# A gated streaming-encoder block on eight cores: memory's statistics moved between the gate strips, five weight slots, and the first strips' products by parts

## The chip, the cores and the metric

One Trainium2 chip, all eight of its cores. Each core computes 256 of the 2048 tokens, with a halo of 64 tokens ahead of them, and reads all weights itself; the cores do not talk to one another. The metric is the device time in microseconds of the slowest core. "Granted clock" is the share of TensorE's full clock that the chip allowed.

## What is computed

The block is one layer, in float32:

```
h = rmsnorm(x)                              # 2048 x 1024
q_a, k_a, v_a, z_b, q_m = split(h @ w_in)   # 1536 columns
o_a = sliding_window_attention(rope(q_a), rope(k_a), v_a, sinks)
o_b = spatial_gating(gelu(z_b))             # layer norm, 128 x 128 mix
k_m, v_m = split(rmsnorm(mem) @ w_mem_kv)   # 256 memory tokens
o_m = cross_attention(q_m, k_m, v_m)
g = sigmoid(h @ w_gate + b_gate)            # 3 x 1024 gates
x = x + (g0 * (o_a @ wb_a) + g1 * (o_b @ wb_b) + g2 * (o_m @ wb_m)) @ w_out
x = x + relu(rmsnorm(x) @ w1)**2 @ w2       # 4096 wide
out = rmsnorm(x)
```

## The kernel before

The weights are cut into strips of 128 x 1024 numbers (512 KB). The strips are numbered in the order of the work: 0 to 3 are keys and queries and come with x (`XW`), 4 is the last of the queries, 5 the values, 6 and 7 the gelu branch's u, 8 and 9 its z by token, 10 and 11 the memory queries q_m, 12 and 13 memory's values V by token, 14 and 15 memory's keys K, 16 to 39 the 24 gate strips, then branch, output and feed-forward strips.

Every float32 product is made from three products of a high and a low part (`product`, L227): W_hi x H_hi, W_hi x H_lo, W_lo x H_hi, 8 chunks of 128 rows, so 24 matmuls a strip. Each strip goes through four hands. SP loads it into one of four RAW buffers (`load`, L192), once DVE is done with the strip four before. ACT copies it to `W_hi` (`split_hi`, L551, L557), once PE is done with the strip that held the slot. DVE subtracts to get `W_lo` (`split_lo`, L799, L804). PE multiplies. There are four W slots, and DVE makes the low half three strips ahead (`LO_AHEAD`). Each engine's program is a list written out by hand, with semaphore waits, and is carried out in that order; a wait holds up everything behind it on its engine.

Beside the strips, ACT and DVE do the small work in between:

- x's row statistics: DVE folds squares, PE sums over partitions (`token_stat`, L285), POOL takes the power -0.5, DVE copies it into rows (`rows_of`, L809, `x_rows`), PE turns them (`spread`, L274), ACT copies the result to `x_rstd_bc`, by which DVE evicts (`evict`, L862), first v_raw (strip 5), then u. Strip 7 uses the bank of strip 5.
- the rotary angles: DVE reduces them in two parts (`angles`, L868 to L883), ACT takes SIN, the absolute value and COS (L636 to L639), DVE scales both (`scale_angles`, L887, L888) and rotates keys (`turn_keys`) and queries in three steps (`turn_queries`, L902, L904, L907). The first scores (`swa_scores`, L356) need the third.
- memory: `memT` arrives in two halves in `mem_x`. ACT squares it (`mem_squares`, L597) and makes M_hi chunk by chunk (`mem_hi`, L566); DVE makes M_lo (`mem_low`, L815) and folds the squares (`mem_fold`, L846). PE needs M_lo chunk k for step k of the by-token strips 12 and 13 (`by_token`, L254 to L271). Before those strips it sums the squares over the partitions (L336), which waits for the last fold. DVE evicts V (`evict_tokens`) and K (L967) once POOL's power and, for K, its spread are there.

In the gate strips, slot g of each engine handles gate strip 16 + g, and attention is laid between them by `ATTEND`: chunk n's scores stand ahead of gate strip 3n + ATTEND on PE, its exponentials on ACT and its row maxima on DVE in the same slot.

## Time and profile before

| | us |
|---|---|
| median of 3 runs (384.29 to 384.87) | 384.3 |
| the profiled execution | 384.56 |
| its span, slowest core (core 6) | 382.7 |
| the other cores' spans | 378.1 to 381.5 |
| PE busy on core 6 | 368.9 (96%) |
| PE weight loads busy | 331.1 (87%) |
| DVE busy | 269.9 (71%) |
| ACT busy | 211.9 (55%) |
| POOL busy | 26.2 (7%) |
| read from memory | 66.72 MB |

Time in the profile counts from the first instruction of the core shown. PE's matmuls are pipelined: one starts 0.12 us after the one before while the row gives it 0.28 us, so progress is read from starts. The same holds for DVE and ACT to a lesser degree, where the next operation may start 0.1 us before the row of the one before ends. A row gives start, duration, engine, line, operation, output and inputs, and in brackets the idle time before it and what ended it.

### The profile page before, as it was taken

What the parts mean: (1) busy time and instruction counts of PE and PEld (TensorE: products, weight loads), DVE (VectorE), ACT (ScalarE), POOL (GpSimd) and SP (SyncE); (2) the same over time, 40 slices, a digit from 0 to 9 for tenths busy, and PEclk for the clock granted to TensorE, in tenths of its full rate; (3) what the DMA queues carried; (4) which work ended last, traced back from release to release, by engine and by line L of the source; (5) the groups of instructions that cost most, each with busy time, mean ns of one, the idle gap of its engine ahead of it and who ended that gap; (6) DMA issues with size and microseconds to landing.
All of it is one profiled execution on the core that took longest, in us unless ns stands there. A gap on an engine that the chain in (4) does not pass through costs nothing.

```text
span 382.7 us, 6071 instructions; the slowest of 8 cores (378.1 to 382.7 us)
## 1 busy us (share of the span) xinstructions
PE 368.9 (96%) x2369; PEld 331.1 (87%) x2369; DVE 269.9 (71%) x407; ACT 211.9 (55%) x366; POOL 26.2 (7%) x37
## 2 busy tenths in 40 slices
PE   8999779999999999999999999999999999999993
PEld 6999778999999999997888888888888888888882
DVE  2985699778788745999988774488555884388653
ACT  4964853865765654354666764466435654365531
POOL 0050020000200000652000000000000000000000
PEclk9999989999999999999999999999999999999998
DMA  7979745354534355444685677456764666645503
GB/s 198 312 237 266 282 148 184 117 163 163 166 120 156 113 166 179 151 164 147 197 259 173 185 215 218 150 182 172 253 205 127 199 184 245 188 138 195 168 2 110
DMA packets 19500, 68.85 MB, mean 180 GB/s; under 512 B 2256, under 2 KB 2384, under 8 KB 19472
## 3 DMA queue, kind: packets, MB, share of 16 engines
q1 hardware_dynamic: 19008, 67.51, 55.9%
q0 software_dynamic: 320, 0.69, 0.6%
q8 instruction: 19, 0.31, 0.3%
q10 hardware_dynamic: 144, 0.26, 0.2%
q14 instruction: 9, 0.07, 0.1%
HBM read 66.72 MB, written 1.05 MB: 177 GB/s over the span
## 4 chain that ended last, share of the span: by engine, by line
PE 77%; DMA 8%; DVE 5%; issue 4%; POOL 3%; ACT 2%; SPq 1%; POOLq 0%; DVEq 0%; ACTq 0%
PE PS L460 19%; PE PS L461 9%; PE PS L231 7%; PE PS L529 7%; PE PS L531 7%; PE PS L530 7%; PE PS L232 7%; PE PS L233 7%; DMA mem_x<-memT 4%; DMA RAW<-weights 4%; POOL z_raw L1255 1%; PE PS L274 1%; DVE W_lo L804 1%; POOL z_raw L1253 1%; SPq L201 1%
## 5 line engine op out<-in xcount | busy, mean ns | idle before, releaser
L804 DVE TENSOR_TENSOR W_lo<-RAW,W_hi 128x1024 fp32r<-128x1024 f32 x116 | 144.6, 1248 | 38.4 <-ACT W_hi L557 38.1
L557 ACT ACTIVATE W_hi<-RAW 128x1024 fp32r<-128x1024 f32 x116 | 122.3, 1056 | 81.0 <-PE PS L531 43.0
L460 PE MATMUL PS<-H,W_hi 128*128 128x512 f32 x256 | 90.7, 399 | 0.0
L461 PE MATMUL PS<-H,W_lo 128*128 128x256 f32 x256 | 72.0, 281 | 0.0
L231 PE MATMUL PS<-H,W_hi 128*128 128x256 f32 (+1 forms) x240 | 69.9, 291 | 1.7 <-DVE W_lo L804 1.7
L232 PE MATMUL PS<-H,W_hi 128*128 128x256 f32 (+1 forms) x240 | 68.2, 284 | 0.0
L233 PE MATMUL PS<-H,W_lo 128*128 128x256 f32 (+1 forms) x240 | 68.1, 284 | 0.0
L460 PEld LDWEIGHTS PS<-H,W_hi 128*128 128x128 f32 x256 | 48.2, 188 | 11.8
L231 PEld LDWEIGHTS PS<-H,W_hi 128*128 128x128 f32 x240 | 46.0, 191 | 4.8 <-issue 4.2
L461 PEld LDWEIGHTS PS<-H,W_lo 128*128 128x128 f32 x256 | 48.4, 189 | 0.1
L232 PEld LDWEIGHTS PS<-H,W_hi 128*128 128x128 f32 x240 | 46.0, 192 | 0.0
L233 PEld LDWEIGHTS PS<-H,W_lo 128*128 128x128 f32 x240 | 46.0, 192 | 0.0
L1161 DVE TENSOR_TENSOR XW<-PS,XW 128x256 f32<-128x256 f32 x32 | 13.6, 424 | 25.0 <-ACT XW L766 25.0
L766 ACT ACTIVATE XW<-PS 128x256 f32<-128x256 f32 x32 | 12.2, 382 | 31.8 <-PE PS L461 31.6
L529 PE MATMUL PS<-W_hi,O_hi 128*128 128x512 f32 x64 | 25.0, 390 | 0.0
L529 PE MATMUL PS<-W_hi,M 128*128 128x512 f32 x64 | 25.0, 390 | 0.0
L530 PE MATMUL PS<-W_lo,O_hi 128*128 128x512 f32 x64 | 25.0, 390 | 0.0
L530 PE MATMUL PS<-W_lo,M 128*128 128x512 f32 x64 | 24.9, 390 | 0.0
L531 PE MATMUL PS<-W_hi,M 128*128 128x512 f32 x64 | 24.9, 389 | 0.0
L531 PE MATMUL PS<-W_hi,O_lo 128*128 128x512 f32 x64 | 24.9, 389 | 0.0
L460 PE MATMUL PS<-M,W_hi 128*128 128x512 f32 x64 | 23.1, 404 | 0.6 <-DVE W_lo L804 0.4
L1223 POOL TENSOR_TENSOR st<-st,mh 128x1 f32<-128x1 f32 (+2 forms) x6 | 6.4, 1062 | 226.1 <-DVE st L1200 201.6
(188 smaller groups left out, 615.7 us busy)
## 6 DMA issues: line engine op xcount, KB each, us to landing
RAW<-weights SPq DMA_DIRECT2D x116, 512.0 KB, 4.2
XW<-xw SPq DMA_DIRECT2D x7, 416.0 KB, 9.0
mem_x<-memT SPq DMA_DIRECT2D x2, 512.0 KB, 12.6
yT<-G SPq DMA_DIRECT2D x3, 256.0 KB, 2.8
C<-small SPq DMA_DIRECT2D x1, 640.0 KB, 12.3
XW<-XW POOLq DMA_DIRECT2D x4, 128.0 KB, 9.9
mem_x<-gfin SPq DMA_DIRECT2D x1, 512.0 KB, 6.8
XW<-xw SPq DMA_DIRECT2D x1, 448.0 KB, 4.0
```

What stands on the lines that cost most here:

```text
L231: pe.matmul(out, wh, hi, start=start, stop=False, skip_group_check=shared)
L232: pe.matmul(out, wh, lo, start=False, stop=False, skip_group_check=shared)
L233: return pe.matmul(out, wl, hi, start=False, stop=stop, skip_group_check=shared)
L460: pe.matmul(out, wh, src[:, k, :, :].rearrange("p v t -> p (v t)"), start=start, stop=False)
L461: return pe.matmul(out[:, 0:T], wl, src[:, k, 0, :], start=False, stop=stop)
L529: pe.matmul(acc(half, t), hi[:, tokens], wh[:, cols], start=begin, stop=False)
L530: pe.matmul(acc(half, t), hi[:, tokens], wl[:, cols], start=False, stop=False)
L531: last = pe.matmul(acc(half, t), lo[:, tokens], wh[:, cols], start=False, stop=end)
L557: act.activation(W_hi[s % W_SLOTS][:], RAW[s % RAW_SLOTS][:], ACT.Copy).then_inc(sig["w_hi"], 1)
L766: act.activation(low_side[i % 2], bank((i + 2) % 3, T, T), ACT.Copy).then_inc(sig["low_side"], 1)
L804: dve.tensor_tensor(lo[:], raw, f32(hi[:]), ALU.subtract).then_inc(sig["w_lo"], 1)
L1161: dve.tensor_tensor(summed[i % 2], bank((i + 2) % 3, T), low_side[i % 2], ALU.add).then_inc(sig["ff1_evicted"], 1)
```

## The change

It has these parts:

1. `W_SLOTS` 5 instead of 4, and with it `LO_AHEAD` 4: ACT may fill a slot while PE is four strips back, and DVE's low half of strip s + 4, not s + 3, stands in slot s of its list.
2. In `first_strips` the four products of one kind stand together (all high x high, then high x low, then low x high), each kind with the wait for its own part only.
3. Memory's squares, folds, column sum, power, rows and spread move back; PE has the column sum ahead of gate strip 1 and the spread ahead of gate strip 3. M_hi moves behind strip 11's split (chunks 0 to 3) and strip 13's (4 to 7); M_lo behind the low halves of strips 13 (0 to 3), 14 (4, 5) and 15 (6, 7). K's two strips share bank 6, and K and V are evicted in gate slots 6 and 8 (`evict_keys` like `evict_values`, times `mem_rstd_bc`).
4. Key and query rotations move one strip or more back, the last two into gate slots 0 and 1, and `ATTEND` is 2, so attention starts two gate strips later.
5. The load of `small` (`C`, 640 KB) moves from ahead of strip 14 to ahead of strip 26, and the memset on it into `layer_norm_rest`.
6. Buffers are shared: x_rows, mem_rows and ff_rows lie in probsT, turns in KM.

```diff
-ATTEND = 0
+ATTEND = 2
...
-RAW_SLOTS, W_SLOTS = 4, 4
+RAW_SLOTS, W_SLOTS = 4, 5
 WARM = 7
 LO_AHEAD = W_SLOTS - 1
...
+        ff_rows, mem_rows, turns = probsT, probsT[:, 3 * P:5 * P], KM[:, 0:TH]
+        x_rows, x_rstd_bc = probsT[:, 0:3 * P], sb("x_rstd_bc", [P, TH])
...
-                if s == 14:
+                if s == 26:
                     sp.dma_start(C[:], small[:, :]).then_inc(rest_loaded, 16)
                 load(s)
...
-                    j = k // 2
-                    pe.wait_ge(sig["half_lo"], k + 1)
-                    pe.wait_ge(sig["h_ready"], k + 1)
-                    for i in range(TOGETHER):
-                        w = slice((k % 2 * TOGETHER + i) * P, (k % 2 * TOGETHER + i + 1) * P)
-                        t = slice(k * TH + (HALO if i else 0), (k + 1) * TH)
-                        out = bank(i, T if i else TH)
-                        pe.matmul(out, W_hi[j][:, w], H_hi[:, t], start=k == 0, stop=False)
-                        pe.matmul(out, W_hi[j][:, w], H_lo[:, t], start=False, stop=False)
-                        last = pe.matmul(out, W_lo[j][:, w], H_hi[:, t], start=False, stop=k == KC - 1)
+                    for weights_at, src, ready in ((W_hi, H_hi, "half_hi"), (W_hi, H_lo, "h_ready"), (W_lo, H_hi, "half_lo")):
+                        pe.wait_ge(sig[ready], k + 1)
+                        for i in range(TOGETHER):
+                            w = slice((k % 2 * TOGETHER + i) * P, (k % 2 * TOGETHER + i + 1) * P)
+                            t = slice(k * TH + (HALO if i else 0), (k + 1) * TH)
+                            first, last_one = k == 0 and ready == "half_hi", k == KC - 1 and ready == "half_lo"
+                            last = pe.matmul(bank(i, T if i else TH), weights_at[k // 2][:, w], src[:, t], start=first, stop=last_one)
...
-            pe.wait_ge(sig["mem_sum"], 3)
-            pe.wait_ge(sig["x_rstd_ready"], 1)
-            token_stat(mem_sq, bank(2), (0, P), sig["mem_stat"])
             pe.wait_ge(sig["v_copied"], 1)
             for j in range(2):
                 by_token(MEM0 + j, j, bank(5), M_both, MEM, 0, sig["mem_ready"])
-            pe.wait_ge(sig["mem_rows_ready"], 1)
-            pe.wait_ge(sig["act_evicted"], 4)
-            spread(mem_rows, bank(3), (0, P), sig["mem_spread"])
-            for s in range(MEM0 + 2, GATE0):
-                bank_free(s)
-                strip(s, bank(s % 2, MEM), M_both, MEM, 0, MEM)
+            for j in range(2):
+                strip(MEM0 + 2 + j, bank(6, MEM, j * MEM), M_both, MEM, 0, MEM)
...
+                if g == 1:
+                    pe.wait_ge(sig["mem_sum"], 3)
+                    pe.wait_ge(sig["act_evicted"], 5)
+                    token_stat(mem_sq, bank(4), (0, P), sig["mem_stat"])
+                if g == 3:
+                    pe.wait_ge(sig["mem_rows_ready"], 1)
+                    pe.wait_ge(sig["mem_ms"], 1)
+                    spread(mem_rows, bank(4), (0, P), sig["mem_spread"])
...
-                act.wait_ge(sig["strip_done"], s - W_SLOTS + 1)
+                if s >= W_SLOTS:
+                    act.wait_ge(sig["strip_done"], s - W_SLOTS + 1)
...
             act.activation(x_rstd_bc[:], bank(2, TH), ACT.Copy).then_inc(sig["x_rstd_ready"], 1)
             split_hi(9)
-            for j in range(2):
-                mem_squares(j)
-            for k in range(3):
-                mem_hi(k)
             split_hi(10)
-            for j in range(2, 4):
-                mem_squares(j)
-            for k in range(3, 6):
-                mem_hi(k)
             split_hi(11)
             act.wait_ge(sig["v_turned"], 1)
             act.activation(v_tok[:], bank(5), ACT.Copy).then_inc(sig["v_copied"], 1)
-            for k in range(6, KC):
+            for k in range(4):
                 mem_hi(k)
             split_hi(12)
...
             split_hi(13)
+            for k in range(4, KC):
+                mem_hi(k)
             split_hi(14)
             evict_qm(0)
+            for j in range(2):
+                mem_squares(j)
             split_hi(15)
             evict_qm(1)
-            act.wait_ge(sig["mem_stat"], 1)
-            mean_square(bank(2, MT), ST_MEM_MS, MT, sig["mem_ms"])
-            split_hi(16)
-            split_hi(17)
-            act.wait_ge(sig["mem_spread"], 1)
-            act.activation(mem_rstd_bc[:], bank(3, MEM), ACT.Copy).then_inc(sig["mem_rstd_ready"], 1)
-            split_hi(18)
-            split_hi(19)
+            for j in range(2, 4):
+                mem_squares(j)
+            for s in range(16, GATE0 + W_SLOTS):
+                split_hi(s)
             act.wait_ge(sig["hb_ready"], 1)
...
+                if g == 0:
+                    act.wait_ge(sig["mem_stat"], 1)
+                    mean_square(bank(4, MT), ST_MEM_MS, MT, sig["mem_ms"])
+                if g == 2:
+                    act.wait_ge(sig["mem_spread"], 1)
+                    act.activation(mem_rstd_bc[:], bank(4, MEM), ACT.Copy).then_inc(sig["mem_rstd_ready"], 1)
...
                 split_lo(s + LO_AHEAD)
-                if s == Z_S + 1:
-                    for i in range(3):
-                        mem_fold(i)
                 if s in (U_S, Z_S):
                     angles(0 if s == U_S else 1)
+                if s == Z_S + 1:
+                    for k in range(4):
+                        mem_low(k)
                 if s == QM_S:
                     scale_angles()
-                if s == QM_S + 1:
+                if s in (QM_S, QM_S + 1):
+                    for k in range(4 + 2 * (s - QM_S), 6 + 2 * (s - QM_S)):
+                        mem_low(k)
+            for j in range(MEM_STRIPS):
+                split_lo(MEM0 + j + LO_AHEAD)
+                if j == 0:
+                    mem_fold(0)
+                if j == 1:
+                    mem_fold(1)
+                    mem_fold(2)
+                if j == 2:
                     turn_keys()
-                if s in (U_S + 1, Z_S + 1, QM_S):
-                    first = (U_S + 1, Z_S + 1, QM_S).index(s) * 3
-                    for k in range(first, min(first + 3, KC)):
-                        mem_low(k)
-                if s == MEM0 - 1:
-                    rows_of(mem_rows, ST_MEM_RSTD, MT, sig["mem_rstd"], sig["mem_rows_ready"])
-            for j in range(MEM_STRIPS):
-                if j == 0:
-                    dve.wait_ge(sig["strip_done"], MEM0 + 1)
-                elif j == 1:
-                    evict_tokens(MEM0, VM, bank(5), ST_MEM_RSTD)
-                else:
-                    if j == 2:
-                        dve.wait_ge(sig["mem_rstd_ready"], 1)
-                    evict(MEM0 + j, KM[:, (j - 2) * MEM:(j - 1) * MEM], bank((MEM0 + j) % 2, MEM), mem_rstd_bc[:])
-                split_lo(MEM0 + j + LO_AHEAD)
-                if j < 3:
-                    turn_queries(j)
-
-            dve.wait_ge(rest_loaded, 16)
-            dve.memset(col(C_WS, 4 * P)[CH:P, :].rearrange("p (g i) -> p g i", i=P)[:, :, 0:CH], 0.0)\
-               .then_inc(sig["setup"], 1)
+                if j == 3:
+                    turn_queries(0)
+
+            def evict_values():
+                dve.wait_ge(sig["strip_done"], MEM0 + 2)
+                dve.wait_ge(sig["mem_rstd"], 1)
+                for t in range(MT):
+                    cols = slice(256 * t, 256 * (t + 1))
+                    dve.tensor_scalar(VM[:, cols], bank(5)[:, cols], st[:, ST_MEM_RSTD + t:ST_MEM_RSTD + t + 1], None, ALU.mult)\
+                        .then_inc(sig["mem_evicted"], 1)
...
+                dve.wait_ge(rest_loaded, 16)
+                dve.memset(col(C_WS, 4 * P)[CH:P, :].rearrange("p (g i) -> p g i", i=P)[:, :, 0:CH], 0.0)\
+                   .then_inc(sig["setup"], 1)
                 dve.wait_ge(sig["ln_rstd"], NT)
...
+                if g < 2:
+                    turn_queries(g + 1)
+                if g == 1:
+                    rows_of(mem_rows, ST_MEM_RSTD, MT, sig["mem_rstd"], sig["mem_rows_ready"])
+                if g == 6:
+                    evict_keys()
+                if g == 8:
+                    evict_values()
```

How it moves instructions, at three places. First DVE, from the eviction of strip 7 (L862) on; L804 is the low half of a strip, L879 and L883 the second part of the angles, L932 the eviction of strips 8 and 9, L846 memory's fold, L815 M_lo. Before:

```order
L862 TENSOR_TENSOR z_raw<-PS,x_rstd_bc 128x256 [waits strip_done]
L804 TENSOR_TENSOR W_lo2<-RAW2,W_hi2 128x1024 [waits w_hi]
L815 SCALAR_TENSOR_TENSOR M<-mem_x,XW,M 128x256 [waits mem_hi] x3
L804 TENSOR_TENSOR W_lo3<-RAW3,W_hi3 128x1024 [waits w_hi]
L879 SCALAR_TENSOR_TENSOR ang<-turns,ang 128x320 [waits angle_step] x2
L883 TENSOR_SCALAR ang<-ang 128x320 [waits angle_step]
L932 TENSOR_SCALAR z_raw<-PS,st 128x256 [waits strip_done]
L932 TENSOR_SCALAR z_raw<-PS,st 128x256
L804 TENSOR_TENSOR W_lo0<-RAW0,W_hi0 128x1024 [waits w_hi]
L846 TENSOR_TENSOR G<-G 128x1024 [waits mem_squared]
```

and of the change:

```order
L862 TENSOR_TENSOR z_raw<-PS,x_rstd_bc 128x256 [waits strip_done]
L804 TENSOR_TENSOR W_lo1<-RAW3,W_hi1 128x1024 [waits w_hi]
L804 TENSOR_TENSOR W_lo2<-RAW0,W_hi2 128x1024 [waits w_hi]
L879 SCALAR_TENSOR_TENSOR ang<-KM,ang 128x320 [waits angle_step] x2
L883 TENSOR_SCALAR ang<-ang 128x320 [waits angle_step]
L932 TENSOR_SCALAR z_raw<-PS,st 128x256 [waits strip_done]
L932 TENSOR_SCALAR z_raw<-PS,st 128x256
L804 TENSOR_TENSOR W_lo3<-RAW1,W_hi3 128x1024 [waits w_hi]
L815 SCALAR_TENSOR_TENSOR M<-mem_x,XW,M 128x256 [waits mem_hi] x4
```

Chunks 0 to 2 of M_lo stood ahead of strip 11's low half and of the angles; all of M_lo now stands behind both, and behind the low halves of strips 12 and 13. The low halves are of strips 10, 11 and 12 before, and of 11, 12 and 13 now.

Then ACT from the split of strip 10 on (L557 before, L559 now); L566 and L568 are M_hi, L597 memory's squares, L631 and L625 v_tok. Before:

```order
L557 ACTIVATE W_hi2<-RAW2 128x1024 [waits strip_done,raw_loaded2]
L597 ACTIVATE G<-mem_x 128x512 [waits mem_loaded1]
L597 ACTIVATE G<-mem_x 128x512
L566 ACTIVATE M<-mem_x,XW 128x256
L566 ACTIVATE M<-mem_x,XW 128x256 [waits mem_loaded1]
L566 ACTIVATE M<-mem_x,XW 128x256
L557 ACTIVATE W_hi3<-RAW3 128x1024 [waits strip_done,raw_loaded3]
L631 ACTIVATE v_tok<-PS 128x512 [waits v_turned]
L566 ACTIVATE M<-mem_x,XW 128x256 x2
L557 ACTIVATE W_hi0<-RAW0 128x1024 [waits strip_done,raw_loaded0]
L636 ACT_TABLE_LOAD
L636 ACTIVATE SIN<-ang,XW 128x320 [waits angle]
```

and of the change:

```order
L559 ACTIVATE W_hi0<-RAW2 128x1024 [waits strip_done,raw_loaded2]
L559 ACTIVATE W_hi1<-RAW3 128x1024 [waits strip_done,raw_loaded3]
L625 ACTIVATE v_tok<-PS 128x512 [waits v_turned]
L568 ACTIVATE M<-mem_x,XW 128x256 [waits mem_loaded0]
L568 ACTIVATE M<-mem_x,XW 128x256 x3
L559 ACTIVATE W_hi2<-RAW0 128x1024 [waits strip_done,raw_loaded0]
L630 ACT_TABLE_LOAD
L630 ACTIVATE SIN<-ang,XW 128x320 [waits angle]
L631 ACTIVATE KM<-ang 128x320
L633 ACTIVATE COS<-KM,XW 128x320 [waits trig]
L559 ACTIVATE W_hi3<-RAW1 128x1024 [waits strip_done,raw_loaded1]
L568 ACTIVATE M<-mem_x,XW 128x256 [waits mem_loaded1]
```

The squares and M_hi between the splits of strips 10 and 11 are gone; M_hi's first four chunks stand between v_tok and the split of strip 12, and SIN still waits for DVE's angle.

Last DVE at the first gates; L904 and L907 are the last two steps of the query rotation, L862 the eviction of a key strip (KM) or of a gate strip (XW). Before:

```order
L804 TENSOR_TENSOR W_lo0<-RAW0,W_hi0 128x1024 [waits w_hi]
L904 TENSOR_TENSOR XW<-XW,COS 128x4x256
L862 TENSOR_TENSOR KM<-PS,mem_rstd_bc 128x256 [waits strip_done,mem_rstd_ready]
L804 TENSOR_TENSOR W_lo1<-RAW1,W_hi1 128x1024 [waits w_hi]
L907 TENSOR_TENSOR XW<-XW 128x4x4x64 [waits q_step]
L862 TENSOR_TENSOR KM<-PS,mem_rstd_bc 128x256 [waits strip_done]
```

and of the change:

```order
L902 TENSOR_TENSOR XW<-XW,SIN 128x4x256 [waits rope_scaled,q_swapped]
L862 TENSOR_TENSOR XW<-PS,x_rstd_bc 128x256 [waits strip_done]
L904 TENSOR_TENSOR XW<-XW,COS 128x4x256
L804 TENSOR_TENSOR W_lo0<-RAW0,W_hi0 128x1024 [waits w_hi]
L862 TENSOR_TENSOR XW<-PS,x_rstd_bc 128x256 [waits strip_done]
L907 TENSOR_TENSOR XW<-XW 128x4x4x64 [waits q_step]
L809 COPY probsT<-st 128x256 [waits mem_rstd]
```

L907 stood ahead of strip 15's eviction; it now stands behind that of the second gate strip, which waits for PE to be done with it.

## Rows read from the trace of the kernel before

**Rows 1.** Cores: span and mean granted clock, slowest and fastest.
```profile
core 6: 382.7 us, clock 0.991
core 7: 378.1 us, clock 0.997
```

**Rows 2.** Waits of PE on core 6 from 5 to 70 us: total, times, longest.
```profile
PE PS L285 <- DVE G L846: 2.5, 1, 2.5
PE PS L231 <- DVE W_lo L804: 1.7, 1, 1.7
...
PE PS L299 <- DVE W_lo L827: 0.5, 1, 0.5
```

**Rows 3.** The same, from 66 us on: the longest.
```profile
PE PS L460 <- DVE W_lo L804: 0.4, 1, 0.4
```

**Rows 4.** Busy time by stretch, core 6: behind PE's 2.5 us pause; PEclk, DMA share, GB/s last.
```profile
51.20:55.00 3.80, 3.80 (x21) 3.80 (x21) 3.80 (x8) 0.43 (x3) 2.13 (x1) 0.55 0.38 122
```

**Rows 5.** Timeline of PE on core 6: start, duration, instruction, idle before.
```profile
39.77 0.28 PE L231 MATMUL PS<-H,W_hi 128*128 128x256 f32 x1
39.89 0.28 PE L232 MATMUL PS<-H,W_hi 128*128 128x256 f32 x1
...
50.11 0.61 PE L285 MATMUL PS<-one,G 128*128 128x1 f32 x4 [2.47 <-DVE G L846]
...
63.75 0.28 PE L233 MATMUL PS<-M,W_lo 128*128 128x256 f32 x1
...
64.74 0.71 PE L356 MATMUL PS<-k_rot,XW 64*128 64x128 f32 x8 [0.71 <-issue]
```

**Rows 6.** Strip 11's load: issue on core 6, time to landing, cores 6 and 7.
```profile
26.49 0.33 SPq L195 DMA_DIRECT2D RAW<-weights  x1
...
RAW<-weights SPq DMA_DIRECT2D x1, 512.0 KB, 14.6
...
RAW<-weights SPq DMA_DIRECT2D x1, 512.0 KB, 10.4
```

**Rows 7.** Timeline of ACT on core 6.
```profile
39.83 1.15 ACT L597 ACTIVATE G<-mem_x 128x512 f32<-128x512 f32 x2 [2.54 <-DMA mem_x<-memT]
40.88 1.30 ACT L566 ACTIVATE M<-mem_x,XW 128x256 fp32r<-128x256 f32 x3
42.09 1.04 ACT L557 ACTIVATE W_hi<-RAW 128x1024 fp32r<-128x1024 f32 x1
43.03 0.57 ACT L631 ACTIVATE v_tok<-PS 128x512 f32<-128x512 f32 x1
...
46.67 0.57 ACT L636 ACTIVATE SIN<-ang,XW 128x320 f32<-128x320 f32 x1
...
48.10 1.99 ACT L557 ACTIVATE W_hi<-RAW 128x1024 fp32r<-128x1024 f32 x2
```

**Rows 8.** Timeline of DVE on core 6.
```profile
26.39 0.55 DVE L809 COPY x_rows<-st 128x384 f32<-128x384 f32 x1
...
43.16 1.23 DVE L804 TENSOR_TENSOR W_lo<-RAW,W_hi 128x1024 fp32r<-128x1024 f32 x1 [3.42 <-ACT W_hi L557]
44.30 1.01 DVE L879 SCALAR_TENSOR_TENSOR ang<-turns,ang 128x320 f32<-128x320 f32 x2
45.35 0.33 DVE L883 TENSOR_SCALAR ang<-ang 128x320 f32<-128x320 f32 x1
...
49.98 1.27 DVE L815 SCALAR_TENSOR_TENSOR M<-mem_x,XW,M 128x256 fp32r<-128x256 f32 x3
...
52.37 0.48 DVE L887 TENSOR_TENSOR SIN<-SIN,x_rstd_bc 128x320 f32<-128x320 f32 x1
```

**Rows 9.** Timeline of core 7 around the first scores.
```profile
58.31 1.22 DVE L907 TENSOR_TENSOR XW<-XW 128x1024 f32<-128x1024 f32 x1
...
59.64 0.71 PE L356 MATMUL PS<-k_rot,XW 64*128 64x128 f32 x8 [1.79 <-issue]
```

**Rows 10.** Busy time by stretch, core 6, as rows 4: GB/s moved last.
```profile
38.00:41.00 3.00, 3.00 (x28) 3.00 (x27) 1.74 (x4) 1.17 (x3) 0.00 (x0) 1.00 1.03 405
```

More of the change, by code:

```diff
@@ L110, in build @@
         POS, ident = EARLY[:, 0:TH], EARLY[:, TH:TH + P].bitcast(F32)
-        ang, turns, COS, SIN = (sb(n, [P, TH]) for n in ("ang", "turns", "COS", "SIN"))
-        x_rows, x_rstd_bc = sb("x_rows", [P, 3 * P]), sb("x_rstd_bc", [P, TH])
-        mem_rows, mem_rstd_bc = sb("mem_rows", [P, MEM]), sb("mem_rstd_bc", [P, MEM])
+        ang, COS, SIN = (sb(n, [P, TH]) for n in ("ang", "COS", "SIN"))
+        mem_rstd_bc = sb("mem_rstd_bc", [P, MEM])
         k_raw, k_rot, v_raw = sb("k_raw", [P, TH]), sb("k_rot", [P, TH]), sb("v_raw", [P, TH])
@@ L183, in dve_evictions @@
         def dve_evictions(s):
-            return s - V_S + 1 - (MEM0 - QM_S if s >= MEM0 else 0)
+            return s - V_S + 1 - (GATE0 - QM_S if s >= GATE0 else 0)
         y_part = lambda j: x2[:, j // 2, 512 * (j % 2):512 * (j % 2 + 1)]
@@ L247, in bank_free @@
                     return
-                last = s - 4 if s - 2 in (Z_S, Z_S + 1, MEM0, MEM0 + 1) else s - 2
+                last = s - GATE0 + QM_S if s in (GATE0, GATE0 + 1) else s - 4 if s - 2 in (Z_S, Z_S + 1) else s - 2
                 if QM_S <= last < MEM0:
@@ L360, in swa_turn @@
                 pe.wait_ge(sig["p_ready"], (n + 1))
+                if n == 0:
+                    pe.wait_ge(sig["mem_rstd_ready"], 1)
                 for c in range(4):
@@ L376, in sgu @@
                 pe.wait_ge(sig["ln_ready"], NT)
+                pe.wait_ge(sig["setup"], 2)
                 pe.wait_ge(sig["v_copied"], 1)
@@ L388, in mem_scores @@
                     pe.wait_ge(sig["act_evicted"], 7)
-                    pe.wait_ge(sig["dve_evicted"], dve_evictions(GATE0 - 1))
+                    pe.wait_ge(sig["mem_evicted"], 4)
                 for h in range(4):
@@ L636, in _ @@
             act.activation(SIN[:], ang[:], ACT.Sin, scale=col(C_SIGN)).then_inc(sig["trig"], 1)
-            act.activation(turns[:], ang[:], ACT.Abs).then_inc(sig["trig"], 1)
+            act.activation(turns, ang[:], ACT.Abs).then_inc(sig["trig"], 1)
             act.wait_ge(sig["trig"], 2)
-            act.activation(COS[:], turns[:], ACT.Sin, bias=col(C_HALFPI), scale=-1.0).then_inc(sig["trig"], 1)
+            act.activation(COS[:], turns, ACT.Sin, bias=col(C_HALFPI), scale=-1.0).then_inc(sig["trig"], 1)
             split_hi(13)
+            for k in range(4, KC):
+                mem_hi(k)
             split_hi(14)
             evict_qm(0)
+            for j in range(2):
+                mem_squares(j)
             split_hi(15)
             evict_qm(1)
-            act.wait_ge(sig["mem_stat"], 1)
-            mean_square(bank(2, MT), ST_MEM_MS, MT, sig["mem_ms"])
-            split_hi(16)
-            split_hi(17)
-            act.wait_ge(sig["mem_spread"], 1)
-            act.activation(mem_rstd_bc[:], bank(3, MEM), ACT.Copy).then_inc(sig["mem_rstd_ready"], 1)
-            split_hi(18)
-            split_hi(19)
+            for j in range(2, 4):
+                mem_squares(j)
+            for s in range(16, GATE0 + W_SLOTS):
+                split_hi(s)
             act.wait_ge(sig["hb_ready"], 1)
@@ L872, in angles @@
                     dve.wait_ge(sig["angle_step"], 1)
-                    dve.tensor_scalar(turns[:], ang[:], 1.0 / 6.283185307179586, ROUND, ALU.mult, ALU.add)\
+                    dve.tensor_scalar(turns, ang[:], 1.0 / 6.283185307179586, ROUND, ALU.mult, ALU.add)\
                         .then_inc(sig["angle_step"], 1)
                     dve.wait_ge(sig["angle_step"], 2)
-                    dve.tensor_scalar(turns[:], turns[:], -ROUND, None, ALU.add).then_inc(sig["angle_step"], 1)
+                    dve.tensor_scalar(turns, turns, -ROUND, None, ALU.add).then_inc(sig["angle_step"], 1)
                 for j in (2 * part, 2 * part + 1):
                     dve.wait_ge(sig["angle_step"], 3 + j)
-                    dve.scalar_tensor_tensor(ang[:], turns[:], -TWO_PI_PARTS[j], ang[:], ALU.mult, ALU.add)\
+                    dve.scalar_tensor_tensor(ang[:], turns, -TWO_PI_PARTS[j], ang[:], ALU.mult, ALU.add)\
                         .then_inc(sig["angle_step"], 1)
@@ new lines, in evict_values, with evict_keys @@
+            def evict_values():
[5 more added lines that the diff above has]
+                        .then_inc(sig["mem_evicted"], 1)
+            def evict_keys():
+                dve.wait_ge(sig["strip_done"], GATE0)
+                dve.wait_ge(sig["mem_rstd_ready"], 1)
+                for j in range(2):
+                    dve.tensor_tensor(KM[:, j * MEM:(j + 1) * MEM], bank(6, MEM, j * MEM), mem_rstd_bc[:], ALU.mult)\
+                        .then_inc(sig["mem_evicted"], 1)
```

5 lines of the change are left out of this document (2 added, 3 removed).

## The prediction

> "Same" below means within 0.2% of 384.3 us, 383.5 to 385.1, about what a measurement of this kernel can tell.
>
> **What bounds the kernel now.** I read the spans of the cores first. The slowest core sets the time: core 6 with 382.7 us, while core 7 needs 378.1 [rows 1]. All cores run the same program, so I asked where PE of core 6 stands still and PE of core 7 does not. The PE waits of core 6 up to 70 us hold 0.5 us in the first strips, 1.7 us for a W_lo, and 2.5 us at L285, where memory's column sums wait for DVE's fold L846 [rows 2]. After 66 us its longest wait is 0.4 us [rows 3]: behind the first gates PE is never kept waiting for long, so only the stretch before the gates can give or take time, and a deeper weight buffer has nothing to hide later on.
>
> Behind the 2.5 us pause the granted clock of core 6 is at 0.55 of full over 3.8 us, mostly the 1.2 GHz level instead of 2.4. That costs 3.8 x 0.45 = 1.7 us [rows 4].
>
> PE's own rows give the scale [rows 5]: a 256-wide matmul every 0.12 us, so 24 of them, a strip, take 2.88; memory's column sum at 50.11 and its by-token products right behind, end of strip 15 at 63.75 + 0.12 = 63.87; the first scores (L356) at 64.74, after waiting 0.87.
>
> **The memory chain, which the change rebuilds.** Before, ACT makes M_hi (L566) while it waits for weights anyway, and DVE makes the first M_lo right behind strip 10's low half; PE finds them ready. In the changed order nothing of M is made before strip 11's weights are split, and then each link waits for the other engine. Strip 11's load was issued at 26.49 and landed 14.6 later, at 41.1 [rows 6]. From there, in start-to-start times of the same operations:
>
> - ACT [rows 7]: split of strip 11, 0.94 (42.09 to 43.03); v_tok 0.5; four M_hi at 1.21/3 = 0.40, 1.6; split of strip 12, 1.05. Sum 4.1, at 45.2.
> - DVE [rows 8]: low half of strip 12, 1.14 (43.16 to 44.30); two L879, 1.05; L883, 0.33. Angle at 47.7.
> - ACT [rows 7]: SIN to the end of COS, 1.43 (46.67 to 48.10); split of strip 13, 1.05. At 50.2.
> - DVE [rows 8]: low half of strip 13, 1.14; first M_lo 1.27/3 = 0.42. At 51.8, and with six handovers of some 0.03 each, 52.0.
>
> So M_lo's first chunk comes 11 us after that landing. PE gets there much sooner. Strip 10 began at 39.77 [rows 5]. Two delays come ahead of it: the x_rows copy (0.55 us [rows 8]) now stands behind one more split of 1.14, and v_raw's eviction behind another, on which strip 7's bank waits. Each can cost PE 0 to 1.2 us; I take 1.3 together, as PE had some slack at both. Strips 10 and 11 then run from 41.1 to 46.9. **PE waits from 46.9 to 52.0**, 5.1 us, where it waited 1.7 + 2.5 = 4.2 before. The two removed waits are replaced by one longer one.
>
> The rest is served in pieces. Chunks 0 to 3 keep PE until 54.9. Chunk 4 needs, on ACT after 50.2, four more M_hi (1.6) and the split of strip 14 (1.05): 52.85. DVE, free at 53.1 from the first four M_lo, then needs that strip's low half 1.14, two scalings of 0.48 and one M_lo: 55.5, a wait of 0.6. Chunks 4 and 5 end at 56.95. Chunk 6 needs ACT's q_m copy 0.3, squares 1.05 (39.83 to 40.88) and split 1.05 (55.2), then DVE from 55.9: 1.14 + 0.42, 57.5, a wait of 0.55. By-token ends at 58.95, and strips 14 and 15 at 64.7: **0.85 us later** than 63.87.
>
> **What moved behind that point.** Memory's column sum (four matmuls, 0.5 us [rows 5]) and the turn of its rows (0.1) lay before 63.87 and are now between gate strips, on PE all the same: **+0.6**. Their waits should be covered: the folds L846 end near 63, before gate strip 16 does, and POOL's power has a whole gate strip. The scores no longer wait behind KM, but DVE's last rotation L907 (1.14) now stands behind the eviction of gate strip 17, which waits for PE to finish that strip, and PE's next work is scores(0), which needs L907. The eviction starts 0.3 after the strip, takes 0.34 to the next start, L907 1.14, and the handover 0.19 (core 7: 58.31 + 1.14 = 59.45, PE at 59.64 [rows 9]): 1.97, against 0.87 now: **+1.1**. On core 7 that wait is 1.79 already [rows 9].
>
> **Edits priced at nothing.** First strips in parts: at most the 0.5 us wait [rows 2] goes, but strip 4 needs its low half, whose place in DVE's queue is unmoved, so PE waits there instead; bounds -0.5 and 0, taken 0. Fifth slot: strips after 66 us wait at most 0.4 [rows 3]; bounds -0.4 and 0, taken 0. KM's and VM's evictions in gates 6 and 8 (four of 0.4) are on DVE, whose low halves run a strip further ahead; memory's scores start at gate 14. If that cover were gone, they would cost 1.7. SP issues C behind strip 25's load; its first reader on DVE stands in gate slot 12, and PE reads it from slot 16 on, so a landing of some 12 us is covered. POOL keeps its order; only memory's power starts later, and DVE's copy of it stands behind L907, a strip ahead of PE's turn. Shared buffers hold nothing that is live twice.
>
> **Clock.** The times of before hold the 1.7 us lost [rows 4]; the new ones above are all at full clock. After a pause of 5.1 us I expect the low level again, part of it inside the pause and part of the rest swallowed by the 0.6 us wait. Bounds: 0 (no low stretch) and +1.7 (one wholly in work). I take a third of it, nearer the low end because of those two covers: **+0.6**. The Trainium skill ("TensorE: Matmul & The Clock Gate", The HAM clock gate) says that idleness lowers the array's clock to half and sustained work restores it. By that rule a longer pause is no cheaper than two short ones, and the rows agree so far: the low stretch follows the longer of the two pauses, not the 1.7 us one.
>
> **Sum for core 6:** 0.85 + 0.6 + 1.1 + 0.6 = +3.1 us. The profiled execution took 384.56, 1.9 more than its span; the median of the runs is 384.3. 384.3 + 3.1 = **387.4 us**.
>
> **Rivals.**
> 1. *The landing is early, and the old waits simply go (faster, 12%).* What decides is when strip 11's weights land. With all cores as core 7 (10.4 us after an issue at about 26.1, so 36.5 [rows 6]) M_lo starts at 47.5 and all behind it comes 4.5 us earlier than above: 384.3 + 3.1 - 4.5 = 382.9. It breaks even when the landing comes 3.1 us sooner than 41.1, and is faster than can be told from no change from 3.9 us on. For it: `C` (640 KB) leaves this stretch on all eight cores. Against it: C stood behind strips 11 to 13 in each core's queue, so it only helps a core whose neighbour is ahead.
> 2. *Some of that (12%).* Landing 1.5 us sooner gives 385.9. The Trainium skill ("HBM Reference", Specifications) gives two cores one memory and each 358 GB/s. By that share 640 KB less at the neighbour would be worth up to 1.8 us, an estimate from that page, and the sum would be 385.6. The trace does not hold core 6 to the share: it moved 405 GB/s from 38 to 41 us [rows 10].
> 3. *Low clock twice (13%).* The scores wait of 2 us follows a long one; a second low stretch as in [rows 4] adds 1.7: 389.1.
> 4. *About even (8%).* No low stretch comes (0.6), the waits for chunks 4 and 6 vanish (1.15), and the landing is 1.3 us sooner: 387.4 - 3.05 = 384.3.
> 5. *The change doesn't do what it says (2%).* The fold could still be late for the column sum in gate 1; then its wait is only moved, 387.4 + 1 = 388.4.
>
> **How the numbers follow.** Forecast 53%, with its own range 386.3 to 388.4. Faster is rival 1 and 3 points of 4, 15%; same the other 5 of 4 and 5 of 2, 10%; slower the rest, 75%. The range takes in rivals 2, 3 and 4's upper part: 383.8 to 389.6.
>
> **What would show each step.** PE: one wait of about 5 us at L269 (first by-token product of memory), released by DVE L815; two smaller ones at chunks 4 and 6; one of 1.8 at L346; none at L286. ACT: idle ahead of SIN, waiting for the angle. Strip 11's wait for W_lo gone. Wrong: if the first M_lo starts before PE has ended strip 11, or less than 9 us after strip 11's landing, or if core 6 is no longer among the slow ones.

## The result and the profile after

The changed kernel takes **389.15 us** (median of 5 runs, 386.79 to 401.71), where the kernel before, run beside it, takes 384.87 (5 runs, 384.29 to 385.67). The ratio is **1.008, 95% interval 1.0049 to 1.0112**: slower by 3.1 us, between 1.9 and 4.3. It is taken from three of the five runs (386.79, 387.66 and 389.15 us). The profiled execution took 386.79 us with a span of 385.0; before it was 384.56 and 382.7 [rows 1].

In the other two, and in many runs of the experiments, some cores, mostly in pairs, show a mean clock under 0.95 (in the traces of e1 to e4 a core of such a pair stands at 0.81 for some 150 us), which moves the time by more than the change does.

The experiments are therefore compared by the *mean span* of cores, each set against the kernel before on the same chip. In set A (e1 to e4) it is taken over the cores whose mean clock was over 0.98 (before: 380.27 ± 0.14). In set B (e5 to e8), where no core was spared, it is the median over the runs of the mean of all eight (before: 384.76; resampled, its standard error is 0.2, and 0.4 to 1 for the four kernels of the set). In set C (e9 to e12) it is that of cores 4 to 7, leaving out runs with one of them under 0.95 (before: 380.25 ± 0.25). Behind ± stands one standard error. The changed kernel itself was run again only in set B.

The cores of the profiled execution: span and mean granted clock.

```profile
core 1: 383.9 us, clock 0.992
...
core 3: 383.7 us, clock 0.993
...
core 6: 385.0 us, clock 0.987
core 7: 382.1 us, clock 0.997
```

Every core has grown, by 0.6 us (core 2) to 5.2 (core 1), core 6 by 2.3, and the mean of the eight by 2.9. The rows of before are [rows 1].

Waits of PE on core 6 from 5 to 80 us: total, times, longest.

```profile
PE PS L269 <- DVE M L815: 2.3, 1, 2.3
PE PS L346 <- DVE XW L907: 1.7, 1, 1.7
PE PS L275 <- DVE probsT L809: 1.0, 1, 1.0
PE PS L232 <- DVE W_lo L804: 0.6, 1, 0.6
PE PS L232 <- DVE v_raw L862: 0.3, 1, 0.3
PE PS L299 <- ACT W_hi L578: 0.2, 1, 0.2
```

Against [rows 2] the column sum's 2.5 us and strip 11's 1.7 for W_lo are gone. In their place stand M_lo's first chunk (L269), the copy of x_rows (L275), a W_lo of strip 4 and v_raw (both L232). The scores (L346) wait for the last rotation. On core 3 the first of these is longer:

```profile
PE PS L269 <- DVE M L815: 3.7, 1, 3.7
```

The two waits in PE's timeline on core 6: start, duration, instruction, idle before.

```profile
49.74 0.35 PE L269 MATMUL PS<-W_hi,M 128*128 128x256 f32 x1 [2.26 <-DVE M L815]
```
```profile
70.90 1.05 PE L346 MATMUL PS<-k_rot,XW 64*128 64x128 f32 x8 [1.74 <-DVE XW L907]
```

The chain to M_lo begins with strip 11's load (SP, core 6): it is issued at 27.08, the first of the two in the row, and lands 11.7 us later. Before, 14.6 [rows 6].

```profile
27.08 1.47 SPq L196 DMA_DIRECT2D RAW<-weights  x2
```
```profile
RAW<-weights SPq DMA_DIRECT2D x1, 512.0 KB, 11.7
```

ACT on core 6 from that landing on:

```profile
38.80 1.06 ACT L559 ACTIVATE W_hi<-RAW 128x1024 fp32r<-128x1024 f32 x1 [3.63 <-DMA RAW<-weights]
39.77 0.58 ACT L625 ACTIVATE v_tok<-PS 128x512 f32<-128x512 f32 x1
40.25 1.69 ACT L568 ACTIVATE M<-mem_x,XW 128x256 fp32r<-128x256 f32 x4
41.84 1.04 ACT L559 ACTIVATE W_hi<-RAW 128x1024 fp32r<-128x1024 f32 x1
...
45.47 0.56 ACT L630 ACTIVATE SIN<-ang,XW 128x320 f32<-128x320 f32 x1 [1.28 <-DVE ang L883]
...
46.90 1.04 ACT L559 ACTIVATE W_hi<-RAW 128x1024 fp32r<-128x1024 f32 x1
```

And DVE:

```profile
42.92 1.23 DVE L804 TENSOR_TENSOR W_lo<-RAW,W_hi 128x1024 fp32r<-128x1024 f32 x1 [1.80 <-ACT W_hi L559]
44.06 1.01 DVE L879 SCALAR_TENSOR_TENSOR ang<-KM,ang 128x320 f32<-128x320 f32 x2
45.11 0.33 DVE L883 TENSOR_SCALAR ang<-ang 128x320 f32<-128x320 f32 x1
...
47.97 1.23 DVE L804 TENSOR_TENSOR W_lo<-RAW,W_hi 128x1024 fp32r<-128x1024 f32 x1 [1.75 <-ACT W_hi L559]
49.12 1.67 DVE L815 SCALAR_TENSOR_TENSOR M<-mem_x,XW,M 128x256 fp32r<-128x256 f32 x4
```

The links alternate: DVE waits 1.80 for ACT's split of strip 12, ACT 1.28 for DVE's angle, DVE 1.75 for ACT's split of strip 13. That is why PE waits while neither engine is full. From the landing at 38.80 to PE's start at 49.74 it is 10.9 us.

Busy time by stretch on core 6 (PE, PEld, DVE, ACT, POOL; then PEclk, DMA share, GB/s):

```profile
50.00:52.00 2.00, 2.00 (x14) 2.00 (x14) 2.00 (x5) 2.00 (x5) 0.00 (x0) 0.66 0.68 244
52.00:54.00 2.00, 2.00 (x11) 2.00 (x11) 2.00 (x5) 2.00 (x5) 0.00 (x0) 0.50 0.55 117
...
70.00:75.00 5.00, 4.10 (x24) 3.91 (x25) 3.51 (x7) 2.26 (x11) 0.00 (x0) 0.66 0.65 177
```

Behind each of the two pauses the clock is low: 2 x 0.34 + 2 x 0.5 = 1.7 us lost behind the first, 5 x 0.34 = 1.7 behind the second. Before there was one such stretch, of the same 1.7 us [rows 4].

The account of core 6 is then this. Waits: before 2.5 + 1.7 + 0.5 and 0.7 ahead of the scores, 5.4 [rows 2, 5]; now 6.1, so +0.7. Clock: +1.7. Together +2.4, and its span grew by 2.3.

Core 6 is not typical, though. Over all eight cores, PE's waits from 5 us up to and with the first scores sum to 2.0 to 5.4 us before (mean 3.8) and 5.4 to 7.5 now (mean 6.2): +2.4 on the mean. Low stretches between 45 and 80 us number five before (one each on cores 0, 1, 2, 3 and 6) and six now (cores 0, 1, 3 and 5, and two on core 6): at 1.7 us each, +0.2 on the mean. Of the mean growth of 2.9 us the longer waits are most, and 0.3 stay without a name; on single cores up to 2 us do (core 1's waits grew by 3.4, its span by 5.2). In the kernel before, core 1's wait ahead of the first scores was 1.8 us, where core 6 had 0.7:

```profile
PE PS L356 <- issue: 1.8, 1, 1.8
```

And core 5 paused as long as core 6 at the column sum, with the clock full behind it:

```profile
48.01 0.61 PE L285 MATMUL PS<-one,G 128*128 128x1 f32 x4 [2.47 <-DVE G L846]
```
```profile
48.00:54.00 6.00, 5.99 (x50) 5.99 (x51) 5.97 (x13) 2.60 (x5) 2.12 (x1) 1.00 0.33 103
```

### The profile page after: what moved, and what is told of

Same layout as the page of the kernel before. It is cut to its first block, busy times and chain, and to the rows that moved or that the text cites. A ratio compares the mean times of both kernels' runs of the same rounds, so it can differ in the third digit from the quotient of the medians.

```text
span 385.0 us, 6060 instructions; the slowest of 8 cores (381.1 to 385.0 us)
## 1 busy us (share of the span) xinstructions
PE 370.4 (96%) x2369; PEld 332.0 (86%) x2369; DVE 269.6 (70%) x407; ACT 211.6 (55%) x366; POOL 25.4 (7%) x37
## 4 chain that ended last, share of the span: by engine, by line
PE 76%; DMA 7%; DVE 4%; issue 4%; ACT 3%; POOL 3%; SPq 2%; POOLq 0%; ACTq 0%; DVEq 0%
PE PS L461 19%; PE PS L462 9%; PE PS L232 7%; DMA RAW<-weights 7%; PE PS L531 7%; PE PS L530 7%; PE PS L532 7%; PE PS L233 7%; PE PS L234 7%; POOL z_raw L1271 1%; PE PS L275 1%; DVE W_lo L804 1%; ACT W_hi L559 1%; POOL z_raw L1269 1%; SPq L202 1%
## 5 line engine op out<-in xcount | busy, mean ns | idle before, releaser
L804 DVE TENSOR_TENSOR W_lo<-RAW,W_hi 128x1024 fp32r<-128x1024 f32 x116 | 144.6, 1248 | 41.0 <-ACT W_hi L559 40.7
L559 ACT ACTIVATE W_hi<-RAW 128x1024 fp32r<-128x1024 f32 x116 | 122.3, 1055 | 84.9 <-PE PS L532 41.3
L232 PE MATMUL PS<-H,W_hi 128*128 128x256 f32 (+1 forms) x240 | 70.6, 294 | 0.9 <-DVE W_lo L804 0.6
L232 PEld LDWEIGHTS PS<-H,W_hi 128*128 128x128 f32 x240 | 46.5, 194 | 4.2 <-issue 2.6
L766 ACT ACTIVATE XW<-PS 128x256 f32<-128x256 f32 x32 | 12.2, 382 | 31.8 <-PE PS L462 31.6
L1239 POOL TENSOR_TENSOR st<-st,mh 128x1 f32<-128x1 f32 (+2 forms) x6 | 5.5, 924 | 243.2 <-DVE st L1216 201.6
```

The source lines that it names most:

```text
L232: pe.matmul(out, wh, hi, start=start, stop=False, skip_group_check=shared)
L559: act.activation(W_hi[s % W_SLOTS][:], RAW[s % RAW_SLOTS][:], ACT.Copy).then_inc(sig["w_hi"], 1)
L766: act.activation(low_side[i % 2], bank((i + 2) % 3, T, T), ACT.Copy).then_inc(sig["low_side"], 1)
L804: dve.tensor_tensor(lo[:], raw, f32(hi[:]), ALU.subtract).then_inc(sig["w_lo"], 1)
```

## The experiments

### Which pause costs what (set A)

**e1_early_m**: M_hi goes ahead of ACT's splits of strips 10 (chunks 0 to 3) and 11 (4 to 7), M_lo behind DVE's low halves of the same two strips.

```diff
+            for k in range(4):
+                mem_hi(k)
...
+            for k in range(4, KC):
+                mem_hi(k)
...
-            for k in range(4):
-                mem_hi(k)
...
-            for k in range(4, KC):
-                mem_hi(k)
...
-                if s == Z_S + 1:
-                    for k in range(4):
+                if s in (U_S, U_S + 1):
+                    for k in range(4 * (s - U_S), 4 * (s - U_S + 1)):
...
```

> The changed kernel with memory's high and low parts made early: ACT makes chunks 0 to 3 of M_hi ahead of strip 10's split and 4 to 7 ahead of strip 11's, DVE the low parts behind the low halves of strips 10 and 11; statistics, slots, rotations and ATTEND stay. Theory A (M's place in the lists is the loss): PE's wait for M_lo ahead of the first by-token product of memory (2.3 us on the slowest core, 1.3 to 3.7 on the others) and the low-clock stretch behind it (1.6) go, so 2.5 to 4 us off, ratio to before 0.998 to 1.002. Rival B (PE would be held there anyway, by strip 11's late landing or by strip 12's low half): under 1 us off, ratio 1.005 to 1.008.

Measured: mean span 380.32 ± 0.30, that is +0.05 against the kernel before. The wait at L269 for M is gone (on two cores one of 0.5 and 0.7 for a W_lo is left there), the one for L907 stays at 1.7 to 2.7.

**e2_early_q**: all three query steps stand in strip 15's block, ahead of the first gate.

```diff
+                    turn_queries(1)
+                    turn_queries(2)
...
-                if g < 2:
-                    turn_queries(g + 1)
```

> The changed kernel with all three steps of the query rotation ahead of the first gate strip's eviction. Theory A: the wait of 1.74 us for DVE L907 ahead of the first scores goes, and on the slowest core the low-clock stretch behind it (1.2 to 1.7 us lost), so 1.7 to 3 us off: ratio to before 1.000 to 1.004. Rival B: DVE is late then, gate strip 16's eviction comes 2.3 us later, strip 18 or the low halves of 19 and 20 wait, and under 0.7 us comes off: ratio 1.006 or more.

Measured: 381.22 ± 0.28, +0.95 against before. The wait for L907 is gone on every core, that for M stays on seven of eight, 1.0 to 4.7 us long.

**e3_early_mq**: both edits.

> Both edits in one. If the two waits are separate losses they add up: 5 to 6.5 us off the changed kernel, 2 to 3.5 us under the kernel before, ratio 0.991 to 0.995. If removing one only moves the stop to the other or to a third place: ratio 0.998 or more.

Measured: 377.61 ± 0.17, 2.7 under the kernel before. The wait for M is gone; that for L907 is left at 0.9 to 1.0 us on four cores. The changed kernel was not run beside these, so its place has to be taken from elsewhere: its own five runs, on another chip, have 383.90 ± 0.26 over the cores with a clock over 0.98, which is +3.6, and set B gives +4.1 on one chip. From +3.6, e1 takes 3.6, e2 2.7 and both together 6.3; from +4.1 it is 4.1, 3.2 and 6.8. The two add up within 0.5 us, so they are two separate losses, and what is left is a gain over before.

The program as a whole was not faster on that chip, though: 393.93 us against 384.21, as a pair of cores stood at 0.81 in it (cores 6 and 7, of which core 6 below). The same holds for e1 (397.03), e2 (395.7) and e4 (397.53).

```profile
core 5: 378.1 us, clock 0.996
core 6: 391.7 us, clock 0.920
```

**e4_fill**: two matmuls nobody reads ahead of memory's first by-token product, one ahead of the first scores, so that PE does work in the pauses.

```diff
+            for _ in range(2):
+                pe.matmul(bank(7, T), warm[:, 0:P], warm, start=True, stop=True)
...
```

> The changed kernel with three matmuls on constants into an unused bank, 0.8 us each (as the warm-up's): two ahead of strip 12's wait for M_lo, one ahead of the first scores' wait for the rotation. They leave no wait shorter than needed and add nothing to the result. Theory C (the low clock is a cost of its own): PE still waits for the same operations, the times of M_lo and L907 do not move, but the clock stays at full behind both: 1.5 to 3 us off on cores that showed a low stretch, ratio 1.001 to 1.005. Rival D (the clock falls all the same, or the fill only delays PE): ratio 1.007 to 1.011.

Measured: 382.46 ± 0.26, some 1.4 under the changed kernel. On five cores PE's clock is full from 45 to 75 us (two more stood at 0.81); on core 2, where the wait for M was still 4.3 us, it falls as in the changed kernel:

```profile
50.00:52.00 2.00, 0.36 (x3) 0.40 (x4) 2.00 (x4) 2.00 (x5) 0.00 (x0) 1.00 0.00 0
52.00:54.00 2.00, 2.00 (x11) 2.00 (x11) 2.00 (x5) 2.00 (x5) 0.00 (x0) 0.50 0.84 262
```

That agrees with a part of the loss being clock and the rest waiting: the changed kernel's six low stretches of 1.7 us are 1.3 us on the mean of eight cores. But across chips a difference of 1.4 us is not sharp. In the profiled execution of the changed kernel itself the low stretch at 50 to 55 us stands on cores 0, 3, 5 and 6, whose waits for M are 2.2 to 3.7 us, and on none of the four with 0.8 to 1.8. The second, at 70 to 75, stands on cores 1 and 6 alone, though all eight wait the same 1.7. The kernel before is no tidier: its pause at L285 is 2.5 us on cores 0, 5 and 6 and 2.0 on core 3, with a low stretch behind it on 0, 3 and 6 and none on core 5; its wait of 1.8 us ahead of the scores has one behind it on cores 1 and 2, and none on 4, 5 and 7. Each of these stretches stands behind a pause, but the length of the pause doesn't settle it, and what else decides it is open.

### Which part of the change makes the pauses (set B)

**e5_again**: the changed kernel, as the yardstick.

> The changed kernel itself once more, as the measure for the runs beside it. Mean span of its undisturbed cores 383.4 to 384.3 us, 3 to 4 us over the kernel before's; PE's waits for M_lo and for DVE L907 as in its first profile (1.3 to 3.7 us and 1.7 us).

Measured: 388.89, +4.1 against before. The longest wait for M is 0.5 to 4.2 us, that for L907 1.7 on every core.

**e6_four_slots**: `W_SLOTS` is 4 again, and `LO_AHEAD` 3 with it.

```diff
-RAW_SLOTS, W_SLOTS = 4, 5
+RAW_SLOTS, W_SLOTS = 4, 4
```

> The changed kernel with four weight slots, and so low halves three strips ahead; everything else stays. Theory A2 (the extra lead is what closes the chain: with four slots strip 12's low half stands behind the second part of the angles, and M_lo behind strip 12's low half, not strip 13's, so neither the angles nor SIN, COS and strip 13's split lie ahead of M_lo): M_lo's first chunk comes some 6 us after strip 11's landing, before PE gets there, the wait for M_lo goes, x_rows and v_raw no longer hold PE (0.7 to 1.3 us), and the mean span falls by 2.5 to 4.5 us; only the wait for L907 stays. Rival E (the order of memory's steps alone is the loss, slots don't matter): the wait for M_lo stays within 1 us of what it is, mean span down by under 1.3 us.

Measured: 385.68, 3.2 under the changed kernel, ratio to before 1.0097 (1.0011 to 1.0183). The wait for M is gone on six cores, and at most 0.8 and 1.3 us long on two; those of L275 and of L232 for v_raw are gone as well. On core 5:

```profile
PE PS L346 <- DVE XW L907: 1.7, 1, 1.7
PE PS L299 <- ACT W_hi L578: 0.2, 1, 0.2
```

So M's new place costs little by itself. It costs because one more low half, that of strip 13, now stands in front of it on DVE, and that one needs ACT's split of strip 13, which stands behind SIN and COS. What is left, +0.9, is no gain over before.

**e7_c14**: the load of C ahead of strip 14 again.

```diff
-                if s == 26:
+                if s == 14:
```

> The changed kernel with the load of C ahead of strip 14's, as before. If C's 640 KB delayed strip 11 (theory of the earlier landing): strip 11 lands 1 to 2.3 us later and PE's wait for M_lo grows by as much, mean span up 0.5 to 1.5 us. If the landing was earlier by chance or for another reason: landings and mean span within 0.4 us of the changed kernel's.

Measured: 388.88, where e5 has 388.89, each with a standard error of 0.6 to 1. The landing says more. Strip 11 lands at 38.0 on the mean of the cores, and at 38.3 in e5: moving C did not bring it forward. C is issued at 31.6 to 32.8 us in this run, ahead of that landing, so it could have delayed it.

**e8_first_only**: the kernel before with the first strips by parts, and nothing else.

```diff
-                    pe.wait_ge(sig["half_lo"], k + 1)
-                    pe.wait_ge(sig["h_ready"], k + 1)
+                    for weights_at, src, ready in ((W_hi, H_hi, "half_hi"), (W_hi, H_lo, "h_ready"), (W_lo, H_hi, "half_lo")):
+                        pe.wait_ge(sig[ready], k + 1)
...
```

> The kernel before with the first strips' products by parts and nothing else. PE's wait for W_lo in the first strips (0.5 us) goes and one of 0.3 to 0.8 us ahead of strip 4 takes its place: strip 4 starts within 0.2 us of before, mean span within 0.3 us. If strip 4's low half were not the limit: 0.5 us faster.

Measured: 384.94, +0.2, ratio 1.0044 (0.9932 to 1.0155). The wait for W_lo in the first strips is gone; four cores have one for W_hi there instead, of 0.3 to 0.9 us, and two cores one of strip 4 for its W_lo. The interval allows a gain or a loss of some us; nothing here shows one.

### The lead, the slots, and a version without the pauses (set C)

**e9_four_q**: e6 and e2 together, the changed kernel with four slots and the query steps ahead of the gates.

> The changed kernel with four weight slots again, and with all three of the steps that turn the queries in the block of strip 15 put ahead of the first gate. If the two pauses of TensorE after the change (for the low half of memory's statistics, and for the rotated queries ahead of the first scores) come from the lead of the weight stream and from the place of the query steps, both go: no wait of over 1 us on M_lo or XW on most cores, and 6 to 7 us under the changed kernel on the same chip (3.2 for the slots and 2.7 to 2.9 for the queries as measured apart), so 2 to 3 us under the kernel before, ratio 0.992 to 0.995. If the two gains are one and the same time (TensorE catches up with VectorE in either way), they don't add: 3 to 4 us under the changed kernel, about the time of the kernel before.

Measured: 376.91 ± 0.10, **3.3 under the kernel before**; the whole program 387.4 us against 390.15 (medians of 8 and 11 runs), ratio 0.993. With the changed kernel at +3.6 to +4.1, figures of other chips, that is 6.9 to 7.5 us under it, where e6's 3.2 and e2's 2.7 make 5.9: the two gains add at the least. Of the wait for M 1.0 and 0.4 us are left on two cores. Core 5, its only wait of PE from 5 to 80 us, and the two stretches:

```profile
PE PS L299 <- ACT W_hi L578: 0.5, 1, 0.5
```
```profile
50.00:55.00 5.00, 5.00 (x44) 5.00 (x43) 4.86 (x6) 4.00 (x6) 0.00 (x0) 1.00 0.63 209
70.00:75.00 5.00, 5.00 (x45) 4.71 (x44) 3.93 (x8) 3.37 (x6) 0.00 (x0) 1.00 0.77 236
```

**e10_lead3**: five slots, but a lead of three strips for the low halves.

```diff
-LO_AHEAD = W_SLOTS - 1
+LO_AHEAD = W_SLOTS - 2
```

> Five slots for the weight halves as in the change, but the low halves prepared three strips ahead and no longer four. Theory A, the lead is the cause (the split of strip 12 stands ahead of the memory statistics on ScalarE and VectorE because of the lead, not because of the number of buffers): as with four slots, the wait for M_lo gone or under 1 us on most cores, 3 to 4 us under the changed kernel on the same chip. Theory B, the fifth slot itself costs (earlier issue of the load of the strip, other addresses): within 1 us of the changed kernel.

Measured: the wait for M is gone or short (0 to 1.3 us, on half of the cores none), as theory A says. The time is not: 384.03 ± 0.42, +3.8 against before, and still +2.7 over the cores with a clock over 0.98. The loss sits elsewhere. From 80 to 200 us PE of core 5 is busy 4.9 us less than in the changed kernel, and ACT waits for weights there, which it doesn't in the changed kernel or in e6. PE in turn waits for DVE's normalised attention weights (L1014), 2.7 us on core 5 and 1.4 to 1.7 on cores 4, 6 and 7, where the changed kernel has no such wait:

```profile
ACT W_hi L559 <- DMA RAW<-weights: 17.4, 14, 2.8
```
```profile
PE PS L275 <- DVE mem_x L1014: 2.7, 1, 2.7
```

Theory A holds for the pause: four positions of lead on DVE make it, not a fifth buffer. By the code ACT's split of strip s + 5 takes a RAW buffer that DVE's low half frees, and with the lead at three that buffer, and so the load, comes late. That would mean that slots and lead have to go together; it is argued from the code and not tried. My expectation of 3 to 4 us under the changed kernel missed.

**e11_sin_late**: ACT's split of strip 13 stands ahead of SIN and COS.

```diff
+            split_hi(13)
...
-            split_hi(13)
```

> The changed kernel with the split of strip 13 on ScalarE moved ahead of the sine and cosine of the angles, nothing else. My chain from the landing of the load of strip 11 to M_lo runs through those functions (sine starts 1.3 us late for the angles, and takes its table and its time), so VectorE gets the high half of strip 13 some 1.5 to 2.5 us sooner: first M_lo 8.5 to 9.5 us after the landing in place of 10.9, the wait of TensorE shorter by as much, and the mean of the spans 1.5 to 2.5 us under the changed kernel. Rival: VectorE's own queue holds M_lo up (low half of strip 12, angles, low half of strip 13), then the landing-to-M_lo time stays within 0.5 us of 10.9 and the spans stay within 0.5 us.

Measured: 381.65 ± 0.27, +1.4 against before and so 2.2 to 2.7 under the changed kernel. On core 5 strip 11 lands at 37.72 and M_lo starts at 46.19, 8.5 us later:

```profile
37.72 1.06 ACT L559 ACTIVATE W_hi<-RAW 128x1024 fp32r<-128x1024 f32 x1 [3.79 <-DMA RAW<-weights]
```
```profile
45.06 1.22 DVE L804 TENSOR_TENSOR W_lo<-RAW,W_hi 128x1024 fp32r<-128x1024 f32 x1
46.19 1.67 DVE L815 SCALAR_TENSOR_TENSOR M<-mem_x,XW,M 128x256 fp32r<-128x256 f32 x4
```

DVE no longer waits for ACT ahead of strip 13's low half, and each core's waits for M sum to 0.2 to 1.9 us, where they summed to 1.5 to 3.7. The link through the angles, SIN and COS is a real part of the chain, 1.8 us of its 10.3 to M_lo's start.

**e12_early_mq**: e3's kernel once more, beside e9.

> The changed kernel with memory's statistics high and low ahead of the splits of strips 10 and 11, and the query steps ahead of the first gate: the same kernel as in e3_early_mq, run beside e9_four_q. With both pauses gone I expect the mean of the spans again 5.5 to 6.5 us under the changed kernel and 2.5 to 3 under the kernel before. If e9_four_q has the same time within 0.5 us, the pauses are the whole of the loss and it doesn't matter by which edit they go; if it is slower by over 1 us, the place of M matters beyond the pause.

Measured: 377.70 ± 0.12, 2.55 under before; the program 388.85 us. It is 0.8 ± 0.16 behind e9. It keeps the delay of v_raw (0.2 to 0.3 us on all eight cores) and on four cores that of x_rows (L275, 0.2 to 1.3 us), which four slots remove, and on two cores a wait for L907 of 0.8 and 0.2. I had expected under 0.5 us if the pauses were the whole of the loss and over 1 if M's place mattered beyond them; 0.8 lies between, and these waits, 0.6 us on the mean, are most of it.

## Why the prediction was right, and where it wasn't

- **Sign and size of the whole.** Slower by 3.1 us was forecast, and 3.1 measured (1.9 to 4.3). But on core 6 two terms missed in opposite directions by some 2.8 us each, the wait for M_lo and the clock, so the agreement of the sum is in good part luck.
- **What replaces the two removed waits.** Right in kind and place: one wait at L269 for DVE's L815, none at the column sum, none for strip 11's W_lo. The chain from landing to PE was put at 10.9 us (41.1 to 52.0) and took 10.9; e11 takes 1.8 us out of it by the link that it moves, and e6, which takes a low half out of it, ends most of the wait.
- **The length of that wait** was the term that missed: 5.1 us predicted, 2.3 on core 6, and 3.7 on the worst core. The step that failed is the landing taken at 41.1. It came at 38.8, which is 2.3 of the 2.8 us; for the rest PE reached the wait at 47.5 and not at 46.9. I had taken core 6's 14.6 us [rows 6], the longest of the eight: read for every core, that load took 10.4 to 14.6 before, mean 12.1, and 10.7 to 13.1 after, mean 11.6. As it is issued a little later now, it lands at 38.3 us on the mean, against 38.4 before: on the mean nothing came early, only core 6's load did, by 2.3 us. This is rival 2, by 2.3 us and not 1.5. The reason given for it, C leaving the stretch, falls with e7, and so does the part of it that was worked out from the Trainium skill ("HBM Reference", Specifications): 640 KB less at the neighbour moved nothing that shows.
- **Chunks 4 and 6**: 0.6 and 0.55 predicted, none on core 6, whose PE went at the low clock there. The cores at full clock there (1, 2, 4 and 7) have two further waits each, 0.6 to 0.7 us together.
- **x_rows and v_raw**: 1.3 together predicted, 1.0 + 0.3 measured.
- **The first scores**: 1.97 predicted, 1.74 measured on core 6 and 1.7 on the others; e2 takes it away, and 2.7 us with it. The growth of 1.1 holds for core 6 alone: five cores waited 1.8 us there before.
- **The clock** was the undersized term. I expected a third of one low stretch, 0.6; on core 6 there were two whole ones, 3.4 us. That is rival 3. Both sizes are core 6's: over the eight cores the stretches went from five to six. And the step that tied the low stretch to the longer pause was read from core 6 only, where cores 1 and 2 had theirs behind the scores' wait of 1.8 us. The rule of the Trainium skill ("TensorE: Matmul & The Clock Gate", The HAM clock gate), that idleness lowers the clock to half, agrees with the place of both stretches, 0.66 and 0.50 behind the first pause; but a pause of 1.7 us lowered it on two cores of eight only, and in the kernel before, one of 2.5 us left it full on core 5.
- **Priced at nothing**: C's load (e7: 0.0, give or take 1) holds as far as it was measured. The first strips in parts (e8: +0.2, unclear), with a wait of 0.6 us at strip 4's low half in the changed kernel, as said. **The fifth slot** was priced at -0.4 to 0 as a buffer; its lead was counted in the memory chain, and by e6 slot and lead together are 3.2 of the 4.1 us lost in set B. By e10 the fifth slot without its lead isn't free either. The steps spoke of the rebuilt memory chain where they should have named the lead.

## What to carry to other kernels

A deeper prefetch is not only a buffer: when the order on each engine is written by hand, one more strip of lead puts that strip's work in front of the small work on the engine that leads, and what was just in time comes late. Price it at the handover with the least slack, not where the buffer is used. And a load time read off the slowest core of one execution is an extreme: read the load, the waits and the low stretches on every core, before and after, ahead of pricing any of them. The slowest core's account, however well it adds up, gave the clock 1.7 us where the mean of the cores has 0.2.
